# Expert weights with neighbouring rows on one partition, in a state-space and mixture-of-experts layer

**Profiler page.** How to read it: one execution, slowest core, us unless ns; L and a number is a source line. 1 busy time by engine, 2 the same in 40 slices (tenths; PEclk the granted TensorE clock), 3 DMA queues, 4 the chain that set the end, 5 groups by cost and what they waited for, 6 DMA issues and landing times. The chain is left out here.

```text
span 2278.8 us, 29128 instructions
## 1 busy us (share of the span) xinstructions
PE 1873.9 (82%) x7608; PEld 1293.3 (57%) x7609; DVE 1116.3 (49%) x1657; ACT 716.4 (31%) x804; POOL 292.1 (13%) x405
## 2 busy tenths in 40 slices
PE   1998698579999799999727899889999998888820
PEld 0446443574455595554425677667777776766620
DVE  2672477325555200011175655764644565567638
ACT  1222321130111111111114444653433544456512
POOL 1010000000000000000032112121111212212115
PEclk9997899799999757999858999989999999999965
DMA  6105501351111220111216857885654666688877
GB/s 203 37 19 157 134 28 56 113 191 68 56 56 56 83 92 19 46 56 56 81 67 210 298 189 254 305 322 182 240 202 166 223 251 245 216 318 322 322 300 327
DMA packets 152323, 373.95 MB, mean 164 GB/s; under 512 B 20816, under 2 KB 29088, under 8 KB 151232
## 3 DMA queue, kind: packets, MB, share of 16 engines
q1 hardware_dynamic: 133776, 313.86, 39.4%
q0 software_dynamic: 13872, 49.97, 6.0%
q10 hardware_dynamic: 4624, 9.44, 1.1%
HBM read 308.99 MB, written 64.23 MB: 164 GB/s over the span
## 5 line engine op out<-in xcount | busy, mean ns | idle before, releaser
L1391 DVE TENSOR_TENSOR split<-raw,split 128x2048 f32 (+1 forms) x188 | 428.9, 2290 | 138.0 <-ACT split L1313 137.1
L1047 PE MATMUL UP<-arena 128*128 128x512 f32 x1024 | 449.9, 598 | 8.2 <-issue 7.1
L1313 ACT ACTIVATE split<-raw 128x2048 f32 (+1 forms) x188 | 359.9, 1915 | 208.1 <-DMA raw<-in_moe_w 160.7
L1485 PE MATMUL H<-split,xH 128*128 x736 | 307.8, 418 | 41.1 <-DVE split L1391 39.4
L1047 PEld LDWEIGHTS UP<-arena 128*128 128x128 f32 x1024 | 193.9, 192 | 241.4 <-issue 239.9
L1487 PE MATMUL H<-split,xL 128*128 x736 | 296.2, 402 | 0.0
L1486 PE MATMUL H<-split,xH 128*128 x736 | 295.8, 402 | 0.0
L904 PE MATMUL UP<-arena 128*128 128x512 f32 x512 | 224.1, 596 | 0.0
L757 DVE SCALAR_TENSOR_TENSOR arena<-arena,UP 128x512 f32<-128x512 f32 x32 | 22.0, 688 | 379.4 <-ACT arena L528 377.9
L1485 PEld LDWEIGHTS H<-split,xH 128*128 128x128 f32 x736 | 144.0, 196 | 75.6 <-issue 48.6
L1485 PE MATMUL YB<-split,hH 128*128 (+1 forms) x368 | 149.7, 407 | 20.0 <-DVE hL L1391 19.8
(11 more groups left out here) (223 smaller groups left out, 2041.0 us busy)
## 6 DMA issues: line engine op xcount, KB each, us to landing
raw<-in_moe_w SPq DMA_DIRECT2D x384, 512.0 KB, 4.9
arena<-in_x SPq DMA_DIRECT2D x32, 512.0 KB, 4.3
arena<-y_d SPq DMA_DIRECT2D x32, 512.0 KB, 19.1
arena<-W_d SPq DMA_DIRECT2D x16, 512.0 KB, 3.2
arena<-in_ssm_w_out SPq DMA_DIRECT2D x2, 4096.0 KB, 12.7
arena<-T_d SPq DMA_DIRECT2D x16, 512.0 KB, 3.7
arena<-G_d SPq DMA_DIRECT2D x32, 256.0 KB, 4.1
h_d<-arena SPq DMA_DIRECT2D x16, 512.0 KB, 2.9
```

Source lines behind the costliest of these rows:

```text
L1047: last = nc.tensor.matmul(UP[nh][:, BK * vg:BK * vg + BK], hT[i % 2][:, P * k:P * k + P], w[:, D * vg + BK * nh:D * vg + BK * nh + BK], st ...
L1313: nc.scalar.activation(out, raw[j % RAW][:, :], ACT.Copy).then_inc(s_pH, 1)
L1391: sub = lambda out, a, h: nc.vector.tensor_tensor(out=out, in0=a, in1=h.bitcast(F32), op=ALU.subtract)
L1485: nc.tensor.matmul(out, aH, wH[:, at], start=start, stop=False)
```

**Timings so far.**

| what | before |
|---|---|
| time, median of 3 runs | 2276.37 us (2275.33 to 2284.05) |
| the profiled execution: its own time, which is its span | 2278.8 us |
| TensorE matmul busy | 1873.9 us (82%) |
| VectorE busy | 1116.3 us (49%) |
| ScalarE busy | 716.4 us (31%) |
| GpSimd busy | 292.1 us (13%) |
| HBM read, written | 308.99 MB, 64.23 MB |
| DMA packets | 152323 |

**Task.**

```python
g_prob = jax.nn.softmax(xt @ w_group)                  # xt: (2048, 1024), w_group: (1024, 4)
e_logits = (xt @ w_expert).reshape(n, 4, 8)            # w_expert: (1024, 32)
...
def expert_block(args):
    xb, e = args                                       # xb: (128, 1024)
    return (jax.nn.silu(xb @ w1[e]) * (xb @ w3[e])) @ w2[e]
    # w1[e], w3[e]: (1024, 512), w2[e]: (512, 1024)
yr = lax.map(expert_block, (xr, blk_e)).reshape(cap, d)
out = jnp.zeros((n, d), f32).at[row_token].add(yr * row_gate[:, None])
```

**Modification.** Row `k * 128 + p` of a weight used to lie on partition p; now partition p holds rows `p * 8` to `p * 8 + 7` of w1, w3 and the router's weights, and rows `p * 4` to `p * 4 + 3` of w2. A DMA of a piece of w1 or w3 brings two neighbouring rows, which lie side by side in the source and in `raw`; a piece holds w1's two rows first and then w3's. Each DMA still moves 512 KB. The contraction order of the left operands is permuted to match: VectorE writes `hn2` and `hm` with a step of 128 elements between neighbouring source columns, so that `hn2` goes to DRAM with permuted columns. TensorE's tile offsets into the ring follow the new order within a piece.

```diff
@@ -395,8 +383,8 @@
                 stat(i, ssq, rstd, s_sq, s_rs)
             with nc.allow_non_contiguous_dma(reason="router weights"):
                 pool.wait_ge(s_gd, 32)
-                pool.dma_start(wr[:, :, 0:GR], w_group.rearrange("(k p) e -> p k e", p=P)).then_inc(s_wrl, 16)
-                pool.dma_start(wr[:, :, GR:GR + NE], w_expert.rearrange("(k p) e -> p k e", p=P)).then_inc(s_wrl, 16)
+                pool.dma_start(wr[:, :, 0:GR], w_group.rearrange("(p k) e -> p k e", p=P)).then_inc(s_wrl, 16)
+                pool.dma_start(wr[:, :, GR:GR + NE], w_expert.rearrange("(p k) e -> p k e", p=P)).then_inc(s_wrl, 16)
             for i in range(NT):
                 if i == TAU:

@@ -770,7 +758,9 @@
                 if i >= 1:
                     dve.wait_ge(s_hnd, 16 * i)
                     dve.wait_ge(s_ht, i)
-                nc.vector.scalar_tensor_tensor(out=hn2, in0=h, scalar=rstd2[:, i:i + 1], in1=gB,
+                by_row = lambda ap: ap.rearrange("p (q k) -> p q k", k=DC)
+                nc.vector.scalar_tensor_tensor(out=hn2.rearrange("p (k q) -> p q k", k=DC), in0=by_row(h),
+                                               scalar=rstd2[:, i:i + 1], in1=by_row(gB),
                                                op0=ALU.mult, op1=ALU.mult).then_inc(s_hn, 1)

             copy_states_re(1)
@@ -1160,15 +1150,12 @@

         w1, w3, w2 = weights
         row = bass.ds(e, 1)
-        dst = self.raw[j % RAW].rearrange("p (k n) -> p k n", k=2)
+        dst = self.raw[j % RAW]
         for half in range(2):
-            if j < 4:
-                src = (w1, w3)[half].rearrange("e (k p) f -> p e k f", p=P)[:, row, 2 * j:2 * j + 2, :]
-                sp.dma_start(dst[:, :, FF * half:FF * half + FF],
-                             src.rearrange("p e k f -> p (e k) f")).then_inc(self.s_raw[j % RAW], 16)
-            else:
-                src = w2.rearrange("e (k p) f -> p e k f", p=P)[:, row, 2 * (j - 4) + half, :]
-                sp.dma_start(dst[:, half, :], src.rearrange("p e f -> p (e f)")).then_inc(self.s_raw[j % RAW], 16)
+            w, at = ((w1, w3)[half], 2 * FF * j) if j < 4 else (w2, PC * (j - 4) + D * half)
+            src = w.rearrange("e (p k) f -> p e (k f)", p=P)[:, row, at:at + D]
+            sp.dma_start(dst[:, D * half:D * half + D],
+                         src.rearrange("p e f -> p (e f)")).then_inc(self.s_raw[j % RAW], 16)


 def h_tile(region, i):
@@ -1408,7 +1395,9 @@
             def hidden(g, j):
                 dve.wait_ge(s_sil, g + 1)
                 dve.wait_ge(s_ht, g)
-                nc.vector.tensor_tensor(out=hm[:, :], in0=sil[:, :], in1=H13[j][:, BK:2 * BK], op=ALU.mult).then_inc(s_hm, 1)
+                by_row = lambda ap: ap.rearrange("p (q k) -> p q k", k=FC)
+                nc.vector.tensor_tensor(out=hm[:, :].rearrange("p (k q) -> p q k", k=FC), in0=by_row(sil[:, :]),
+                                        in1=by_row(H13[j][:, BK:2 * BK]), op=ALU.mult).then_inc(s_hm, 1)

             def copy_y(y, j):
                 dve.wait_ge(s_2, y + 1)
@@ -1491,8 +1480,8 @@
                 slot = 2 * ((NPC * e + jp) % RING)
                 return slot * PC if isinstance(slot, int) else pe.snap(slot * PC)

-            def tile(base, k, n):
-                o = base + n * BK + (k % 2) * 2 * BK
+            def tile(base, at):
+                o = base + at * BK
                 return slice(o, o + BK) if isinstance(o, int) else bass.ds(o, BK)

             def first(e, j, jp):
@@ -1502,7 +1491,7 @@
                 for k in (2 * jp, 2 * jp + 1):
                     kk = slice(P * k, P * k + P)
                     for n in range(2):
-                        last = three(H13[j][:, BK * n:BK * n + BK], xH[j][:, kk], xL[j][:, kk], tile(base, k, n),
+                        last = three(H13[j][:, BK * n:BK * n + BK], xH[j][:, kk], xL[j][:, kk], tile(base, 2 * n + k % 2),
                                      k == 0, k == DC - 1)
                 return last

@@ -1523,7 +1512,7 @@
                     for k in (2 * jp - 8, 2 * jp - 7):
                         kk = slice(P * k, P * k + P)
                         for n in range(2):
-                            last = three(YB[:, BK * n:BK * n + BK], hH[:, kk], hL[:, kk], tile(base, k, n),
+                            last = three(YB[:, BK * n:BK * n + BK], hH[:, kk], hL[:, kk], tile(base, 2 * (k % 2) + n),
                                          k == 0, k == FC - 1)
                 last.then_inc(s_2, 1)
```

**Outcome.** Run time went up by 2.1%.

The kernel after takes 2332.14 us (median of 4 runs, 2324.52 to 2334.83) beside 2280.21 us for the kernel before (4 runs): a ratio of 1.0208, 95% interval 1.0165 to 1.0251. It is slower; the interval leaves open whether by a little more or a little less than 2%.

A forecast was written before the change was run, and what follows sets the result against it. TensorE was taken to bound the expert stage. 18 us of starvation given back plus 4 for the stage's ends and the clock, less 4 for strided writes, made 18 us less: 2258 us, range 2236 to 2280.

The forecast's parts named there:

- The bound and the slack: Expert stage: TensorE bounds it, busy 721.75 of 800 us, and is starved a little where experts follow each other quickly.
- I expect w1 and w3 to move about a fifth faster: Weight loads, expert stage: a 1 MB piece takes 2.5 us, not 3.0; some 2 us per one-block expert.
- The sum: Whole kernel: 22 us gained less 4 us for strided writes, so 18 us less, giving 2258 us.
- The diff leaves the bytes alone: Loads of w1 and w3: same bytes, with each run on a partition 4 KB instead of 2 KB.
- Two thirds of the starvation given back: Expert stage, 1300 to 2100 us: of about 27 us that TensorE loses to starvation, 18 us come back.
- The clock: Expert stage: clock 0.95 in starved stretches against 1.00; counted with the stage's two ends as 4 us gained.
- About 4 us: Expert stage: added cost of the strided VectorE writes hn2 and hm, priced from the scan's 274 ns against 225.
- The hn2 part: Strided hn2 write, 1.29 us each in its shape: TensorE waits for it only twice.
- The strongest way to the other side: Strided writes take twice as long, hm holds TensorE 0.7 us longer per block, about 30 us: 2288 us; slower given 0.11.

**Why the prediction was wrong.**

The forecast was 2258 us, faster; measured were 2332.14 us beside 2280.21 us for the kernel before, and in a second timing 2314.64 beside 2284.22 us. **The main cause is the source addresses of the weight loads.** With partition p on neighbouring rows, each DMA picks 4 KB at every 16 KB of the source, where it read one unbroken stretch of 512 KB. With the new loads alone, both strided VectorE writes taken back, the kernel took 2318.98 us beside 2295.9 us, and its expert stage (from the first transpose of gathered rows to the last) 989.9 us for 958.2; with the whole change the stage took 996.3 and 990.5 us in two profiles. When each of those DMAs read one unbroken run of 512 KB, with packets of 4 KB still, the kernel took 2294.93 us and the stage 955.6 us; none of its ten runs was as long as the shortest of the ten with the steps.

**The bound and the slack: right.** TensorE was said to bound the expert stage and to be starved a little where weights stream. The trace after says the same with more of it: busy 706.88 us of 800 where it was 721.75.

**"I expect w1 and w3 to move about a fifth faster": this step failed.** It compared slices at 320 to 385 GB/s while weights stream with slices at 410 to 420 in the last stage and put the difference down to the length of the packets. The packet records of the trace of before show otherwise. From 1300 to 2100 us a packet of 2 KB took 84 ns in the median and one of 4 KB 159 ns, so 4 KB in one packet saves 9 ns of 168, a twentieth and not a fifth. (In the mean it was 190 ns for two packets of 2 KB and 171 for one of 4 KB, a tenth.) The slices held a warning too: between 2000 and 2100 us two of them stood at 398 and 399 GB/s with nothing but 2 KB packets moving. And even the twentieth did not show in the time: with one unbroken run and 4 KB packets the ratio to the kernel before was 1.0007 (0.9964 to 1.0049).

**The sum had no term for the source addresses.** "The diff leaves the bytes alone" was true, and the sum took from it that only the packets' length changes. The median packet of 4 KB after the change is still 159 ns. What changed is how many move at once. While packets of the weights were in flight in the stage, 16 or more packets were in flight together for 68% of the time before, and for 50% after; the same bytes took 727 us in place of 679, at 311 GB/s in place of 329, all queues together. The core has 16 DMA engines, so more often some of them stood idle while others still had packets; the records don't say which. The new loads alone had 47% and 726 us, the same loads from unbroken stretches 68% and 679 us. Weights landed in 5.4 us for 4.9, gathered rows on the same engines in 8.4 for 7.1, and stored rows in 6.9 for 5.9. The new addresses in packets of 2 KB did the same (5.5 us, 52%, stage 993.4 us), so it is the addresses and not the packets' length. A longer tail of slow packets is not the link, though it looks like one: the share of the weights' 4 KB packets over 200 ns, from 1300 to 2100 us, was 5.5% before (those of w2 alone) and 11.5% after, but already 9.3% with unbroken stretches and no loss, and 6.2% for w2 at steps of 16 KB where w1 and w3 moved in 2 KB packets, with the whole loss.

The Trainium skill, "DMA: Bandwidth & Descriptors", "Latency and other measured facts", reports copies that fall from 207 to 103 GB/s as the pitch between partitions' rows in HBM grows from 512 KiB to 4 MiB, and calls its explanation by aliasing of channels an inference. The runs here agree in kind at a far smaller step, 16 KB, and with a far smaller loss, 329 to 311 GB/s while weights are in flight. Why these addresses leave engines idle no run here shows, and other steps than 16 KB were not tried.

**Two thirds of the starvation given back: wrong side.** ScalarE's wait for weights rose from 160.7 to 187.8 us. ScalarE and VectorE split the weights and also do a block's small operations, so late weights make those late, and the lateness surfaced above all as TensorE's wait for the hidden product hm: 42.0 us for 23.5 in the stage. With the new loads alone and hm at its old length that wait was 38.4 us. That the small operations are late because of the splits is inferred from the program, not shown by a run.

**The clock: wrong side.** It was to rise toward 1.00 in the starved stretches. TensorE's granted clock over the stage was 0.96 before and 0.94 after, between its levels of 2.4 and 1.2 GHz; with the same loads from unbroken stretches it was 0.98, and with the new addresses 0.94 or 0.95 at either packet length. So this goes with the loads, and it is half of the loss: for the same matmuls TensorE's busy time rose from 854.7 to 873.5 us, 19 of the 38 us, and its idle time from 103.5 to 122.8, the other 19. Between the stepped and the unbroken loads it was 23 us of busy time and 11 of idle time.

**"About 4 us" for the strided writes: the unit price was too low.** The scan's step that reads and writes a strided column takes 274 ns where the contiguous one takes 225, 49 ns more for 64 columns, or 0.77 ns for each. Read so, that row was the right measure: the hidden product hm went from 683 to 1070 ns and the gate stage's normed rows hn2 from 1286 to 1998, 0.76 and 0.70 ns more for each column. For 512 columns it gives 0.39 us, or 18 us over 46 blocks if all of it were on the path, where the sum took 4 us for both writes. The Trainium skill, "Vector Engine (DVE) Microarchitecture Reference", "Measured stream behaviour on trn2", has 1.71 ns for each column in place of 1.054 when the destination hops 4 KiB at every element; an estimate by it is 0.34 us more for hm and 0.67 for hn2. The trace, whose step is 512 bytes, agrees roughly, with 0.39 and 0.71 us. What this put on the path is not settled. With the writes alone the ratio was 1.0043 with an interval from 0.9998 to 1.0088, which is nothing to 20 us, and the stage was 972.0 us, 13.8 more than before; but added to the new loads they made it 996.3 and 990.5 us where the loads alone had 989.9. The whole change and the loads alone were timed beside different runs of the kernel before, so their ratios don't part the two any finer. The hn2 part was right: TensorE waits for it only at the ends of the two halves, 13.4 us for 12.0.

**The strongest way to the other side** was these writes at twice their length, 2288 us. They came to 1.6 times, and they are not the main cause: with them alone TensorE's wait for hm in the stage was 21.0 us for 23.5. That the kernel did become slower is no merit of this rival.

**What isn't the change.** About 10 us of the 50 between the two profiles lie at 190 to 250 us, in code that the diff leaves alone, where the granted clock was 0.59 for 0.71. The kernel with unbroken runs had 0.59 there too, and the full change profiled a second time 0.70; TensorE first transposed a gate tile at 559.3 us before, at 571.4 us after and with unbroken runs, and at 560.9 us in that second profile. The two timings of the full change, 1.0208 and 1.0135, have intervals that overlap; the loads alone gave 1.0088 and their variant in 2 KB packets 1.0143.

**What to carry to other kernels.**

When a layout of weights is changed so that each partition gets longer runs, look at what all partitions of one DMA read together: 128 runs of 4 KB that join to one stretch of the source moved as before, and the same runs at steps of 16 KB made the weights and the gathers and stores beside them land later, though the median packet took no longer. A slice of a DMA rate below the best one seen is not the price of its packets; read the packets' own times first, and then how many are in flight. Price a strided write by its columns, not by the ratio of two short operations. And where a wait on a small operation grows along with that operation, take the operation's change away alone before believing it: here, with hm as short as ever, the wait for it stood at 38.4 us, against 42.0 and 49.8 with the whole change and 23.5 before it.

**What the runs showed of the hardware.**

- Weights in DMAs of 512 KB, source in steps of 16 KB: 5.3 to 5.5 us to landing in five profiles; in unbroken stretches of 512 KB: 4.5 to 4.9 us in three. While the weights moved, 16 or more packets were in flight together in 47 to 52% of the time with the steps and 65 to 68% without, and all queues together moved 310 to 315 GB/s for 329 to 331.
- A packet from HBM to SBUF took 84 ns for 2 KB and 159 ns for 4 KB, in the median, with the steps and without.
- Other transfers beside such loads land later too: indirect gathers of 4 KB rows from another tensor, on another queue, landed in 8.0 to 8.4 us for 7.1 to 7.6. The 4 KB packets of that queue took 173 to 175 ns in the mean in all eight profiles, so the packets themselves were no slower.
- A VectorE write of float32 with a step of 512 bytes took 1.07 us for 512 columns and 2.00 us for 1024, against 0.68 and 1.29 without a step. The first reads one of its two operands from PSUM, the second all from SBUF.
- The kernel before, in 25 runs on one chip, ranged from 2275.79 to 2322.85 us; the same code ahead of the first transpose of a gate tile ended at 559.3 us in its profile and at 571.4 us in that of the unbroken loads, with a granted clock of 0.71 against 0.59 from 190 to 250 us.
